# Two thirds of the kept convolution rows stored value by value, six half products ahead instead of eight, reciprocals between additions

## The chip, the cores and the metric

The kernel runs on one core of one Trainium2 chip. The metric is the time of one execution on the device, in microseconds; the figure compared is the median of several runs. Engine names follow the profile: PE multiplies matrices (PEld is its weight load), DVE does elementwise work, ACT does activations and copies, POOL and SP here mostly issue DMAs. PS is the matrix accumulator, eight banks of 128 x 512 floats.

## The reference, cut to what matters

One layer of a streaming encoder over 1024 prompt frames and 8 x 16 sample frames (T = 1152 rows, 1024 columns). Attention and recurrence come first; the change touches only the gated MLP behind them and the end of the program:

```python
h2 = rms_norm(x, norm_g[2])
gate, val = jnp.split(h2 @ w_up, 2, axis=-1)                  # w_up 1024 x 6144
gate_c, ffn_conv_new = causal_dwconv(gate, ffn_conv_h, ffn_conv_w, ffn_conv_b)   # width 3
f = (jax.nn.gelu(gate_c) * val) @ w_down                      # w_down 3072 x 1024
x = x + rms_norm(f, norm_g[3])
```

`ffn_conv_new` is an output too: the last two gate rows of the prompt stream and of each of the 8 sample streams, 18 rows of 3072 floats, in the arrays `ffn_conv_p` (2 rows) and `ffn_conv_s` (16 rows).

## The kernel before, in words

The program is written by hand, engine by engine; the order of the code is the order on each engine, and semaphores order the engines against each other. There is no planner.

The 3072 gate channels are 24 tiles of 128 (`FT`), two tiles to a group (`FG`), so 12 groups (`NG`). Every product is made three times, with high and low halves of its operands. For a tile, PE makes the gate product (PS banks 0 to 2) and the value product (banks 3 to 5) in `up_product`, 72 matrix multiplications each (L1570). ACT copies the gate to `gate_pad` (semaphore `gate_evac`), DVE copies the 18 kept columns to `ffn_state[:, j, :]` (L1481, L1482), convolves (`fconv_ready`), ACT applies gelu, DVE multiplies by the value (`f_ready`), ACT and DVE make the high and low halves `f_hi`, `f_lo` (`f_lo_ready`).

With both tiles of a group done, PE makes the down products, L1917: 18 products q of 128 rows x 512 columns (row tile t = q // 2, column half q % 2), each with a first half (tile 0 of the group, `[0]`) and a second half (tile 1, `[1]`), three matrix multiplications each. The first halves of q = 0 to 7 go ahead while `f_lo` of tile 1 is still being made; then their second halves; then q = 8 to 17 whole. Product q lies in bank (6 + q) % 8. DVE adds each to `f_acc` (`add_output`, L1508), semaphore `added`.

Weights come through SP's queue, half by half into the two slots of `raw` (L634, L638), are split by ACT (L1032) and DVE (L1138); the loads of the next group are issued as soon as a slot is free. POOL issues nothing between its last store of the first residual and the end of the program.

In the last group (`is_last`) PE also turns `ffn_state`, four tiles at a time, from 128 x 18 to 18 x 128 (`turn_states(c)`, c = 0 to 5, L1559): two of them after the gate product of tile 0, two after its value product, one after the gate product of tile 1, one after the last value product. They use banks 6 and 7; ACT copies each to 18 x 512 in `raw` or `gains` (`state_rows_out`, L1095), and POOL stores the rows with four DMAs (L817, L819).

The end: when both halves of row tile t are added, ACT squares and sums it and takes the root (L1127, L1129, semaphore `f_sq`); DVE takes the reciprocal (L1534) and multiplies by it and by the gain (`finish`). For t < 6 (`NACC`) that is one operation (L1536), and POOL adds the tile to the output in memory with an accumulating DMA (L812); for t = 6 to 8 it is two (L1542, L1543), and SP stores (L665). DVE's order is: additions 2t and 2t + 1, then `finish(t - 1)`. `step(...)` makes DVE wait for its own instruction's completion:

```python
def finish(t):
    dve.wait_ge(f_sq, t + 1)
    inv = stat[:, SS3 + t:SS3 + t + 1]
    step(dve.reciprocal(inv, inv))
```

Of the kernel before, what the change touches and what calls it, by code (L numbers as in the profile page):

```python
# [27 lines left out]
P = 128  # L28
# [24 lines left out]
NACC = 6  # L53
START = 3e38
# [181 lines left out]
def encoder_step(nc, i, o):  # L236
    with ExitStack() as ctx:
# [104 lines left out]
        state_rows_high = gains[0:18, 1, :]  # L342
# [142 lines left out]
        y_last = sem("y_last")  # L485
        ffn_turned = sem("ffn_turned")
# [183 lines left out]
        def _(pool):  # L670
# [137 lines left out]

            pool.wait_ge(x1_stored, 16 * NT)
            for t in range(NACC):  # L810
                pool.wait_ge(f_normed, t + 1)
                pool.dma_start(rows_of(yp, ys, t), f_acc[:, t, :], accum_op=ALU.add).then_inc(y_stored, 16)  # L812
                if t == 0:
                    pool.wait_ge(ffn_rows_ready, 6)
                    for c0, part in ((0, state_rows_low), (2048, state_rows_high)):
                        w = part.shape[1]
                        pool.dma_start(o["ffn_conv_p"].rearrange("l b k c -> (l b k) c")[:, c0:c0 + w], part[0:FH, :])\  # L817
                            .then_inc(stored, 16)
                        pool.dma_start(o["ffn_conv_s"].rearrange("l b k c -> (l b k) c")[:, c0:c0 + w], part[FH:18, :])\  # L819
                            .then_inc(stored, 16)  # L820
            pool.wait_ge(y_stored, 16 * NACC)
            pool.wait_ge(stored, 16 * 10)
# [3 lines left out]
        def _(act):  # L826
# [265 lines left out]
            def state_rows_out(c):  # L1092
                act.wait_ge(ffn_turned, c + 1)
                part, c0 = (state_rows_low, c * 512) if c < 4 else (state_rows_high, (c - 4) * 512)
                act.activation(part[:, c0:c0 + 512], PS[0:18, 6 + c % 2, :], ACT.Copy).then_inc(ffn_rows_ready, 1)  # L1095

            def ffn_group(g, more):
                for c in range(FG):
                    ffn_tile(g * FG + c, c)
                    if not more and c == 0:  # L1100
                        act.wait_ge(w_lo_ready, R_FFN + 6 * NG)
                        state_rows_out(0)
                        state_rows_out(1)
# [5 lines left out]
                    if not more and c == 0:  # L1109
                        state_rows_out(2)  # L1110
                        state_rows_out(3)
# [22 lines left out]
        def _(dve):  # L1134
# [396 lines left out]
            def finish(t):  # L1531
                dve.wait_ge(f_sq, t + 1)
                inv = stat[:, SS3 + t:SS3 + t + 1]
                step(dve.reciprocal(inv, inv))  # L1534
# [4 lines left out]
                dve.wait_ge(x1_loaded, 32)  # L1539
# [6 lines left out]
            for t in range(NT):  # L1546
                add_output(NG - 1, 2 * t)
                add_output(NG - 1, 2 * t + 1)
                if t >= 1:
                    finish(t - 1)  # L1550
            finish(NT - 1)


        @block.tensor
        def _(pe):
# [366 lines left out]
            def turn_states(c):  # L1922

                if c == 0:
                    pe.wait_ge(added, (NG - 1) * 18 + 18)
                if c >= 2:
                    pe.wait_ge(ffn_rows_ready, c - 1)
# [84 lines left out]
```

## Time and profile before

| | us |
|---|---|
| median of 3 runs | 1467.35 |
| the three runs | 1467.35, 1467.35, 1469.54 |
| profiled execution, its own time | 1469.04 |
| its span, first to last instruction | 1467.3 |
| PE busy in it | 1432.4 |
| DVE busy | 712.4 |
| ACT busy | 465.8 |
| POOL busy | 74.3 |

The span ends with the last store. What lies outside it, 1469.04 - 1467.3, is 1.7 us. The mean granted TensorE clock of the span is 0.994. A busy PE is not PE at its peak, since the matrix multiplications overlap; the chain of waits shows where PE sets the pace.

### The profile page before, as it was taken

What the parts mean: (1) busy time and instruction counts of PE and PEld (TensorE: products, weight loads), DVE (VectorE), ACT (ScalarE), POOL (GpSimd) and SP (SyncE); (2) the same over time, 40 slices, a digit from 0 to 9 for tenths busy, and PEclk for the clock granted to TensorE, in tenths of its full rate; (3) what the DMA queues carried; (4) which work ended last, traced back from release to release, by engine and by line L of the source; (5) the groups of instructions that cost most, each with busy time, mean ns of one, the idle gap of its engine ahead of it and who ended that gap; (6) DMA issues with size and microseconds to landing.
All of it is one profiled execution on the core that took longest, in us unless ns stands there. A gap on an engine that the chain in (4) does not pass through costs nothing.

```text
span 1467.3 us, 20742 instructions
## 1 busy us (share of the span) xinstructions
PE 1432.4 (98%) x8521; PEld 1301.8 (89%) x8521; DVE 712.4 (49%) x1199; ACT 465.8 (32%) x689; POOL 74.3 (5%) x127
## 2 busy tenths in 40 slices
PE   7999999989999999999999999999999999999996
PEld 6999978956677889999999999999999999999895
DVE  6415443177786545535353535344444435353528
ACT  6324434066575434222121212121212121212123
POOL 3000003021000020000000000000000000000001
PEclk9999999999999999999999999999999999999999
DMA  7122113135314224111110111111111111111107
GB/s 247 61 59 58 51 61 113 62 107 178 136 45 144 86 87 129 58 29 58 29 57 29 57 29 57 29 53 32 44 42 32 53 29 57 29 57 29 43 1 178
DMA packets 80813, 100.32 MB, mean 68 GB/s; under 512 B 4474, under 2 KB 64667, under 8 KB 80614
## 3 DMA queue, kind: packets, MB, share of 16 engines
q1 hardware_dynamic: 71608, 67.73, 15.4%
q0 software_dynamic: 9152, 31.84, 6.9%
q8 instruction: 39, 0.64, 0.2%
q14 instruction: 14, 0.11, 0.0%
HBM read 82.93 MB, written 16.62 MB: 68 GB/s over the span
## 4 chain that ended last, share of the span: by engine, by line
PE 95%; DVE 3%; ACT 1%; issue 1%; DMA 0%; SPq 0%; DVEq 0%; ACTq 0%
PE PS L1570 51%; PE PS L1917 19%; PE PS L1885 6%; PE PS L1650 5%; PE PS L1559 4%; PE PS L1725 3%; PE PS L1800 2%; PE PS L1594 2%; PE PS L1656 1%; PE PS L1842 1%; DVE f_acc L1508 1%; PE PS L1748 1%; PE PS L1815 1%; DVE f_acc L1536 1%; DMA x_in<-in_x_prompt 0%
## 5 line engine op out<-in xcount | busy, mean ns | idle before, releaser
L1570 PE MATMUL PS<-act_hi,w_hi 128*128 128x384 f32 x1152 | 208.7, 335 | 0.0
L1570 PE MATMUL PS<-act_hi,w_lo 128*128 128x384 f32 x1152 | 207.9, 334 | 0.0
L1570 PE MATMUL PS<-act_lo,w_hi 128*128 128x384 f32 x1152 | 207.9, 334 | 0.0
L1570 PEld LDWEIGHTS PS<-act_hi,w_hi 128*128 128x128 f32 x1152 | 200.6, 188 | 0.9
L1570 PEld LDWEIGHTS PS<-act_hi,w_lo 128*128 128x128 f32 x1152 | 200.4, 188 | 0.0
L1570 PEld LDWEIGHTS PS<-act_lo,w_hi 128*128 128x128 f32 x1152 | 200.4, 188 | 0.0
L1508 DVE TENSOR_TENSOR f_acc<-f_acc,PS 128x512 f32<-128x512 f32 x216 | 145.3, 686 | 76.8 <-PE PS L1917 76.8
L1917 PE MATMUL PS<-w_hi,f_lo 128*128 128x512 f32 x432 | 168.3, 390 | 0.0
L1917 PE MATMUL PS<-w_lo,f_hi 128*128 128x512 f32 x432 | 168.3, 389 | 0.0
L1917 PE MATMUL PS<-w_hi,f_hi 128*128 128x512 f32 x432 | 168.2, 389 | 0.0
L1032 ACT ACTIVATE w_hi<-raw 128x1024 fp32r<-128x1024 f32 x72 | 72.2, 1049 | 225.6 <-PE PS L1917 219.5
L1481 DVE COPY ffn_state<-gate_pad 128x2 f32 (+1 forms) x24 | 4.1, 170 | 202.8 <-ACT gate_pad L1082 202.8
L1138 DVE TENSOR_TENSOR w_lo<-raw,w_hi 128x1024 fp32r<-128x1024 f32 x78 | 92.2, 1219 | 12.8 <-ACT w_hi L1032 10.2
L1491 DVE TENSOR_TENSOR gate_pad<-PS,gate_conv 128x768 f32<-128x768 f32 x24 | 23.0, 958 | 154.2 <-PE PS L1570 152.8
L1917 PEld LDWEIGHTS PS<-w_hi,f_hi 128*128 128x128 f32 x432 | 81.1, 188 | 16.9 <-ACT gains L1095 0.4
L1917 PEld LDWEIGHTS PS<-w_hi,f_lo 128*128 128x128 f32 x432 | 81.1, 188 | 16.8
L1917 PEld LDWEIGHTS PS<-w_lo,f_hi 128*128 128x128 f32 x432 | 81.1, 188 | 16.6
L1079 ACT ACTIVATE gate_pad<-PS 128x768 f32<-128x768 f32 x24 | 19.5, 813 | 194.8 <-PE PS L1570 194.8
L1090 ACT ACTIVATE f_hi<-gate_pad 128x1152 fp32r<-128x1152 f32 x24 | 28.0, 1168 | 154.7 <-DVE gate_pad L1500 154.7
L1086 ACT ACTIVATE gate_conv<-gate_conv 128x1168 f32<-128x1168 f32 x24 | 28.4, 1182 | 97.9 <-DVE gate_conv L1487 97.9
L1570 PE MATMUL PS<-act_hi,w_hi_all 128*128 128x384 f32 x288 | 52.4, 336 | 0.0
L1570 PE MATMUL PS<-act_hi,w_lo_all 128*128 128x384 f32 x288 | 52.0, 334 | 0.0
(343 smaller groups left out, 1893.1 us busy)
## 6 DMA issues: line engine op xcount, KB each, us to landing
raw<-in_w_up SPq DMA_DIRECT2D x48, 512.0 KB, 4.6
raw<-in_w_down SPq DMA_DIRECT2D x24, 512.0 KB, 4.1
raw<-in_w_in SPq DMA_DIRECT2D x18, 512.0 KB, 4.5
x_in<-in_x_prompt SPq DMA_DIRECT2D x8, 512.0 KB, 3.9
raw<-in_w_out SPq DMA_DIRECT2D x8, 512.0 KB, 3.6
x_res<-in_x_prompt SPq DMA_DIRECT2D x8, 512.0 KB, 4.1
out_y_prompt<-x POOLq DMA_DIRECT2D x8, 512.0 KB, 5.1
out_y_prompt<-f_acc POOLq DMA_DIRECT2D x6, 512.0 KB, 8.3
```

The lines of the kernel that those rows point to most:

```text
L1032: act.activation(w_hi[:, k // 2, (k % 2) * 1024:(k % 2 + 1) * 1024], raw[:, k % 2, :], ACT.Copy)\
L1086: act.activation(gate_conv[:, :], gate_conv[:, :], ACT.Gelu_apprx_tanh).then_inc(gelu_ready, 1)
L1138: return dve.tensor_tensor(out, a, hi.bitcast(F32), ALU.subtract)
L1508: dve.tensor_tensor(acc, acc, PS[:, bank_of(q), :], ALU.add).then_inc(added, 1)
L1559: return pe.transpose(out, in_, ident[0:rows, 0:rows])
L1570: last = pe.matmul(PS[0:width, banks + c, 0:CW], w(wp, k), acts[ap][:, k, c * CW:(c + 1) * CW], start=(n == 0 and k == 0), stop=(n == 2 an ...
L1594: last = pe.matmul(bank_cols(t % 4, DH), acts[ap][:, k, t * P:(t + 1) * P], w0[wp][:, k, :], start=(m == 0 and k == 0), stop=(m == 2 and k ...
L1650: last = pe.matmul(bank_cols(b0 + c, width), acts[ap][:, k, t * P:(t + 1) * P], moving, start=(m == 0 and k == 0), stop=(m == 2 and k == K ...
L1725: last = pe.matmul(PS[:, 2 * s + b, 0:n_b * P], mix[rows, tile, q * P:(q + 1) * P], kt[rows, t, c0:c0 + n_b * P], start=not masked, stop=True,
L1800: last = pe.matmul(PS[64 * s:64 * s + 64, bank, 0:P], vals[:, k0 + b, HD * h:HD * (h + 1)], probs_t_of(2 * v + s)[:, b * P:(b + 1) * P], s ...
L1885: last = pe.matmul(PS[:, mixed_banks(t) + h, :], acts[ap][:, k, c0:c0 + P], wout_tile(wp, h, k), start=(m == 0 and k == 0), stop=(m == 2 a ...
L1917: last = pe.matmul(PS[:, bank_of(q), :], (f_hi, f_lo)[fp][:, k, t * P:(t + 1) * P], w, start=(k == 0 and m == 0), stop=(k == FG - 1 and m ...
```

## The change

Four edits, by part:

1. The kept columns of tiles 0 to 15 (`TURNED_FROM` = 4, of six groups of four tiles) are not turned any more. POOL gets a loop of eight turns, one for each of the MLP's groups 0 to 7: it waits for the convolution of both tiles and issues four DMAs that write `ffn_state` straight to the two outputs, where neighbouring values of one partition lie 3072 floats apart: 128 x 2 and 128 x 16 single values of 4 bytes for each tile. Tiles 16 to 23 are turned as before (c = 4 and 5), and POOL stores them with two DMAs where there were four.
2. PE loses `turn_states(0)` to `turn_states(3)` and the waits in them; ACT loses the four copies `state_rows_out(0)` to `(3)`.
3. In the last group six first halves go ahead (q = 0 to 5), then their six second halves, then q = 6 to 17 whole. The other groups keep eight.
4. DVE takes the reciprocal of row tile t - 1 between the additions 2t and 2t + 1 (a new semaphore `f_inverse` in place of the wait for its own completion), and the multiplication follows behind addition 2t + 1.

```diff
+            state_out = [o[name].rearrange("l b k (j p) -> p j (l b k)", p=P) for name in ("ffn_conv_p", "ffn_conv_s")]
+
+            def store_states(g):
+                pool.wait_ge(fconv_ready, g * FG + FG)
+                for c in range(FG):
+                    j = g * FG + c
+                    for dst, r0, r1 in ((state_out[0], 0, FH), (state_out[1], FH, 18)):
+                        pool.dma_start(dst[:, bass.ds(j, 1), :], ffn_state[:, bass.ds(j, 1), r0:r1],
+                                       allow_slow_non_contiguous=True).then_inc(stored, 16)
+
+            with pool.Fori(0, 2 * TURNED_FROM) as g:
+                store_states(g)
             pool.wait_ge(x1_stored, 16 * NT)
...
-                    pool.wait_ge(ffn_rows_ready, 6)
...
+                    pool.wait_ge(ffn_rows_ready, 6 - TURNED_FROM)
+                    for name, r0, r1 in (("ffn_conv_p", 0, FH), ("ffn_conv_s", FH, 18)):
+                        pool.dma_start(o[name].rearrange("l b k c -> (l b k) c")[:, 512 * TURNED_FROM:],
+                                       state_rows_low[r0:r1, 0:512 * (6 - TURNED_FROM)]).then_inc(stored, 16)
...
-                        state_rows_out(0)
-                        state_rows_out(1)
...
-            def finish(t):
+            def inverse(t):
                 dve.wait_ge(f_sq, t + 1)
                 inv = stat[:, SS3 + t:SS3 + t + 1]
-                step(dve.reciprocal(inv, inv))
+                return dve.reciprocal(inv, inv)
...
             for t in range(NT):
                 add_output(NG - 1, 2 * t)
+                if t >= 1:
+                    inverse(t - 1).then_inc(f_inverse, 1)
                 add_output(NG - 1, 2 * t + 1)
                 if t >= 1:
+                    dve.wait_ge(f_inverse, t)
...
                     finish(t - 1)
...
-                        if is_last and (c, half) == (0, 0):
-                            turn_states(0)
-                            turn_states(1)
-                        if is_last and (c, half) == (0, 1):
-                            turn_states(2)
-                            turn_states(3)
...
-                for q in range(8):
+                ahead = 6 if is_last else 8
+                for q in range(ahead):
...
                 pe.wait_ge(f_lo_ready, g * FG + FG)
-                for q in range(8):
+                for q in range(ahead):
                     down(g, q, [1])
-                for q in range(8, 18):
-                    pe.wait_ge(added, g * 18 + (18 + q - 7))
+                for q in range(ahead, 18):
+                    if q >= 8:
+                        pe.wait_ge(added, g * 18 + (18 + q - 7))
                     down(g, q, [0, 1])
```

PE in the last group, before: the rows are its four up products (three rows of 24 to a product), with the turns of `ffn_state` between them.

```order
L1570 MATMUL PS<-act_hi,w_lo 128x384 x24
L1559 MATMUL PS<-ident,ffn_state 18x128 x8
L1570 MATMUL PS<-act_hi,w_hi 128x384 x24
L1570 MATMUL PS<-act_lo,w_hi 128x384 x24
L1570 MATMUL PS<-act_hi,w_lo 128x384 x24
L1559 MATMUL PS<-ident,ffn_state 18x128 x8
L1570 MATMUL PS<-act_hi,w_hi 128x384 x24
L1570 MATMUL PS<-act_lo,w_hi 128x384 x24
L1570 MATMUL PS<-act_hi,w_lo 128x384 x24
L1559 MATMUL PS<-ident,ffn_state 18x128 x4
```

The same stretch of PE now, where L1570 has become L1585 and L1559 has become L1574.

```order
L1585 MATMUL PS<-act_hi,w_lo 128x384 x24
L1585 MATMUL PS<-act_hi,w_hi 128x384 x24
L1585 MATMUL PS<-act_lo,w_hi 128x384 x24
L1585 MATMUL PS<-act_hi,w_lo 128x384 x24
L1585 MATMUL PS<-act_hi,w_hi 128x384 x24
L1585 MATMUL PS<-act_lo,w_hi 128x384 x24
L1585 MATMUL PS<-act_hi,w_lo 128x384 x24
L1574 MATMUL PS<-ident,ffn_state 18x128 x4
```

Both rows of eight turns are gone; the turns behind the gate product of tile 1, and those behind the last value product, stay.

PE at the down products of the last group, before, with the semaphores that a row waits for: from the first half of product 5, which waits for `f_ready`, to the first second half, which waits for `f_lo_ready`.

```order
L1917 MATMUL PS<-w_hi,f_hi 128x512 [waits f_ready]
L1917 MATMUL PS<-w_lo,f_hi 128x512
L1917 MATMUL PS<-w_hi,f_lo 128x512
L1917 MATMUL PS<-w_hi,f_hi 128x512
L1917 MATMUL PS<-w_lo,f_hi 128x512
L1917 MATMUL PS<-w_hi,f_lo 128x512
L1917 MATMUL PS<-w_hi,f_hi 128x512
L1917 MATMUL PS<-w_lo,f_hi 128x512
L1917 MATMUL PS<-w_hi,f_lo 128x512
L1917 MATMUL PS<-w_hi,f_hi 128x512 [waits f_lo_ready]
```

The same place now (L1917 has become L1932), with the second row of a second half behind it.

```order
L1932 MATMUL PS<-w_hi,f_hi 128x512 [waits f_ready]
L1932 MATMUL PS<-w_lo,f_hi 128x512
L1932 MATMUL PS<-w_hi,f_lo 128x512
L1932 MATMUL PS<-w_hi,f_hi 128x512 [waits f_lo_ready]
L1932 MATMUL PS<-w_lo,f_hi 128x512
```

Six matrix multiplications (the first halves of products 6 and 7) have moved from ahead of product 0's second half to behind the six second halves.

DVE at the end, before: the first additions and the first two row tiles' finishing.

```order
L1508 TENSOR_TENSOR f_acc<-f_acc,PS 128x512 x4
L1534 RECIPROCAL stat<-stat 128x1
L1536 SCALAR_TENSOR_TENSOR f_acc<-f_acc,stat,gains 128x1024
L1508 TENSOR_TENSOR f_acc<-f_acc,PS 128x512 x2
L1534 RECIPROCAL stat<-stat 128x1
L1536 SCALAR_TENSOR_TENSOR f_acc<-f_acc,stat,gains 128x1024
```

The same rows now (L1508 has become L1514, L1534 L1540, L1536 L1545).

```order
L1514 TENSOR_TENSOR f_acc<-f_acc,PS 128x512 x3
L1540 RECIPROCAL stat<-stat 128x1
L1514 TENSOR_TENSOR f_acc<-f_acc,PS 128x512
L1545 SCALAR_TENSOR_TENSOR f_acc<-f_acc,stat,gains 128x1024
L1514 TENSOR_TENSOR f_acc<-f_acc,PS 128x512
L1540 RECIPROCAL stat<-stat 128x1
L1514 TENSOR_TENSOR f_acc<-f_acc,PS 128x512
L1545 SCALAR_TENSOR_TENSOR f_acc<-f_acc,stat,gains 128x1024
```

Each reciprocal has moved ahead of one addition; the first stands behind three additions where it stood behind four.

## Rows read from the trace of the kernel before

**Rows 1.** The page's head and its chain that ended last, by engine.
```profile
span 1467.3 us, 20742 instructions
...
PE 95%; DVE 3%; ACT 1%; issue 1%; DMA 0%; SPq 0%; DVEq 0%; ACTq 0%
```

**Rows 2.** Chain in order of time: start us, us, engine, line; a loop group, then the last.
```profile
1303.37 49.94 PE PS L1570 x288
1353.31 24.52 PE PS L1917 x108
...
1390.34 0.87 PE PS L1559 x8
...
1403.69 0.87 PE PS L1559 x8
...
1436.95 1.31 DVE f_acc L1508 x2
```

**Rows 3.** Timeline of PE, last group's down products: start us, duration, idle before.
```profile
1431.10 0.19 PEld L1917 LDWEIGHTS PS<-w_hi,f_hi 128*128 128x128 f32 x1 [0.41 <-ACT gains L1095]
...
1434.64 0.39 PE L1917 MATMUL PS<-w_hi,f_hi 128*128 128x512 f32 x1
...
1436.00 0.39 PE L1917 MATMUL PS<-w_hi,f_hi 128*128 128x512 f32 x1
```

**Rows 4.** Timeline of DVE and ACT, from the last f_lo to the first finish.
```profile
1432.81 1.36 DVE L1138 TENSOR_TENSOR f_lo<-gate_pad,f_hi 128x1152 fp32r<-128x1152 f32 x1 [1.23 <-ACT f_hi L1090]
...
1436.95 2.66 DVE L1508 TENSOR_TENSOR f_acc<-f_acc,PS 128x512 f32<-128x512 f32 x4 [2.78 <-PE PS L1917]
...
1438.28 1.06 ACT L1127 ACTIVATE square<-f_acc 128x1024 f32<-128x1024 f32 x1 [5.50 <-DVE f_acc L1508]
...
1439.79 0.16 DVE L1534 RECIPROCAL stat<-stat 128x1 f32<-128x1 f32 x1 [0.18 <-ACT stat L1129]
...
1439.99 1.29 DVE L1536 SCALAR_TENSOR_TENSOR f_acc<-f_acc,stat,gains 128x1024 f32<-128x1024 f32 x1
```

**Rows 5.** Timeline of DVE at the end: one row tile's period, and the last instruction.
```profile
1446.97 0.68 DVE L1508 TENSOR_TENSOR f_acc<-f_acc,PS 128x512 f32<-128x512 f32 x1
1447.57 0.15 DVE L1534 RECIPROCAL stat<-stat 128x1 f32<-128x1 f32 x1
...
1447.76 1.28 DVE L1536 SCALAR_TENSOR_TENSOR f_acc<-f_acc,stat,gains 128x1024 f32<-128x1024 f32 x1
...
1448.96 1.28 DVE L1508 TENSOR_TENSOR f_acc<-f_acc,PS 128x512 f32<-128x512 f32 x2
...
1464.20 0.69 DVE L1543 TENSOR_TENSOR f_acc<-f_acc,x_back 128x512 f32<-128x512 f32 x1
```

**Rows 6.** Timeline of DVE: two short copies, neither waiting, in the last group.
```profile
1418.43 0.17 DVE L1481 COPY ffn_state<-gate_pad 128x2 f32<-128x2 f32 x1 [10.35 <-ACT gate_pad L1082]
1418.51 0.17 DVE L1482 COPY ffn_state<-gate_pad 128x16 f32<-128x16 f32 x1
```

**Rows 7.** Timeline of POOL, and DMA issues (KB each, median us to landing): small pieces.
```profile
259.64 0.94 POOL L743 DMA_DIRECT2D out_fox_logf_p<-logf  x1 [3.07 <-DVE logf L1266]
260.58 0.56 POOL L745 DMA_DIRECT2D out_fox_logf_s<-logf  x1
...
out_fox_logf_p<-logf POOLq DMA_DIRECT2D x1, 16.0 KB, 3.5
out_fox_logf_s<-logf POOLq DMA_DIRECT2D x1, 2.0 KB, 3.4
```

**Rows 8.** Timelines of DVE, SP and ACT in one loop group, 707.6 to 782.1.
```profile
757.61 0.96 DVE L1491 TENSOR_TENSOR gate_pad<-PS,gate_conv 128x768 f32<-128x768 f32 x1 [6.54 <-PE PS L1570]
...
763.06 1.48 SPq L638 DMA_DIRECT2D raw<-in_w_down  x2
...
720.17 0.81 ACT L1079 ACTIVATE gate_pad<-PS 128x768 f32<-128x768 f32 x1 [9.11 <-PE PS L1570]
...
782.22 2.01 ACT L1032 ACTIVATE w_hi<-raw 128x1024 fp32r<-128x1024 f32 x2 [19.96 <-PE PS L1917]
```

More of the change, by code:

```diff
@@ L53 @@
 NACC = 6
+TURNED_FROM = 4
 START = 3e38
@@ L485, in encoder_step @@
         y_last = sem("y_last")
+        f_inverse = sem("f_inverse")
         ffn_turned = sem("ffn_turned")
@@ L813, in _ @@
                 if t == 0:
-                    pool.wait_ge(ffn_rows_ready, 6)
[L815 to L820, printed above, removed]
+                    pool.wait_ge(ffn_rows_ready, 6 - TURNED_FROM)
+                    for name, r0, r1 in (("ffn_conv_p", 0, FH), ("ffn_conv_s", FH, 18)):
+                        pool.dma_start(o[name].rearrange("l b k c -> (l b k) c")[:, 512 * TURNED_FROM:],
+                                       state_rows_low[r0:r1, 0:512 * (6 - TURNED_FROM)]).then_inc(stored, 16)
             pool.wait_ge(y_stored, 16 * NACC)
-            pool.wait_ge(stored, 16 * 10)
+            pool.wait_ge(stored, 16 * (8 + 4 * FG * TURNED_FROM))
         @block.scalar
@@ L1092, in state_rows_out @@
             def state_rows_out(c):
-                act.wait_ge(ffn_turned, c + 1)
-                part, c0 = (state_rows_low, c * 512) if c < 4 else (state_rows_high, (c - 4) * 512)
-                act.activation(part[:, c0:c0 + 512], PS[0:18, 6 + c % 2, :], ACT.Copy).then_inc(ffn_rows_ready, 1)
+                n = c - TURNED_FROM
+                act.wait_ge(ffn_turned, n + 1)
+                act.activation(state_rows_low[:, n * 512:(n + 1) * 512], PS[0:18, 6 + c % 2, :], ACT.Copy)\
+                   .then_inc(ffn_rows_ready, 1)
             def ffn_group(g, more):
@@ L1108, in ffn_group @@
                     ffn_hi(g * FG + c, c)
-                    if not more and c == 0:
-                        state_rows_out(2)
-                        state_rows_out(3)
                     if more:
@@ L1528, in _, with finish @@
             ffn_tiles(NG - 1, False)
-            def finish(t):
+            def inverse(t):
                 dve.wait_ge(f_sq, t + 1)
                 inv = stat[:, SS3 + t:SS3 + t + 1]
-                step(dve.reciprocal(inv, inv))
+                return dve.reciprocal(inv, inv)
+            def finish(t):
+                inv = stat[:, SS3 + t:SS3 + t + 1]
                 if t < NACC:
@@ L1547, in _ @@
                 add_output(NG - 1, 2 * t)
+                if t >= 1:
+                    inverse(t - 1).then_inc(f_inverse, 1)
                 add_output(NG - 1, 2 * t + 1)
                 if t >= 1:
+                    dve.wait_ge(f_inverse, t)
+                    if t - 1 == NACC:
+                        dve.wait_ge(x1_loaded, 32)
                     finish(t - 1)
+            inverse(NT - 1).then_inc(f_inverse, 1)
+            dve.wait_ge(f_inverse, NT)
             finish(NT - 1)
@@ L1954, in ffn_group @@
                     turn_states(5)
-                    pe.wait_ge(ffn_rows_ready, 5)
+                    pe.wait_ge(ffn_rows_ready, 5 - TURNED_FROM)
                 pe.wait_ge(w_lo_ready, g * 6 + (R_FFN + 6))
```

8 lines of the change are left out of this document (2 added, 6 removed).

## The prediction

> **What bounds the kernel now.** Three views, in this order. The page's chain by engine first [rows 1]: the reader is to see that the end of the program is a chain of PE work for 95% of the span and of DVE work for 3%, and that DMA has none of it. So an edit counts where it shortens that chain, and two of the four edits touch it only in the last 90 us. Then the chain in order of time [rows 2]: a loop group is 49.94 us of up products (four, so 12.485 us each) and 24.52 us of down products, with nothing between, 74.46 us in all. In the last group the chain has two rows more, eight turns of 0.87 us each, and at 1436.95 it goes over from PE to DVE and never comes back. Last the timelines of that end [rows 3 to 5]: PE makes first halves until 1436.00 although `f_lo` is ready at 1432.81 + 1.36 = 1434.17; DVE stands idle for 2.78 us until the first whole product, and then has one addition or finishing after the other up to 1464.20 + 0.69 = 1464.89. The span ends 2.4 us later, with the last store, which no edit touches.
>
> All sums below are made in that profiled execution (1469.04 us, of which 1467.3 are the span); it lies 1.69 us above the median of the three runs, so I take the difference and set it against 1467.35.
>
> **Edit 2, the turns taken out of PE.** Sixteen of 24 turns go, as two rows of eight, and both stand in the chain: 2 x 0.87 = 1.74 us [rows 2]. What would be late next? Nothing that I can see: in the loop the same four products run with no turn between them in 49.94 us, so the copies, the convolution and the multiplication between them keep up with products that follow at once. The two turns of four that stay keep their place and their waits; 0.41 us of PE idle at product 1, whose bank ACT must empty [rows 3], stays as well. The four ACT copies that go lie where ACT is idle; I count them as nothing. Bounds: 0 if something did cover the turns, 1.74 as the chain has it. Taken: 1.74.
>
> **Edit 3, six first halves ahead.** Products 6 and 7 have their first halves from 1434.64 to 1436.00 [rows 3], 1.36 us, behind the time at which `f_lo` is ready (1434.17, [rows 4]). Taken out from there, product 0's second half starts at 1434.64 (product 5's first half ends then, 0.47 us behind `f_lo`, so PE does not wait), and DVE's first addition comes at 1436.95 - 1.36 = 1435.59. PE's total is the same, so its last product ends when it did; the products from 6 on now come every 1.36 us, 2.72 a row tile, which is slower than DVE's period (below). That is no bound as long as PE is ahead: product 6 is there at about 1435.59 + 5 x 0.68 + 1.36 = 1440.3, and DVE wants it at 1442.8 by the periods below; over the five tiles up to t = 8 PE loses some 0.24 us each, 1.2 in all, of a lead of 2.5. So DVE sets the pace to the end.
>
> **Edit 4, the reciprocals.** It does two things. At the first tile it makes the 1.36 us smaller. Second addition done to reciprocal was 1439.79 - 1438.28 = 1.51 us (square, sum, root [rows 4]). In the new order the second addition ends at 1438.28 - 1.36 = 1436.92, the root is there at 1438.43, and DVE, which has only one more addition to do (until about 1437.6) where it had two, waits about 0.85 us in front of the reciprocal, with the fourth addition queued behind it. Nobody waits for that addition but the finishing. Then: reciprocal 1438.43, addition 0.08 later, multiplication 0.60 later, 1439.11; before, 1439.99. So edits 3 and 4 give 0.88 us there, not 1.36.
>
> At the tiles behind it the period shrinks. Before, from start to start: addition 0.60 (twice), reciprocal 0.19 (it must complete before the multiplication starts), multiplication 1.20: 2.59 us [rows 5]. Now the reciprocal has an addition behind it that doesn't wait for it. A short operation on DVE with nothing to wait for holds the next one for 0.08 us (starts at 1418.43 and 1418.51, busy 0.17 [rows 6]). So 0.60 + 0.08 + 0.60 + 1.20 = 2.48, 0.11 less, in seven periods (finishing of tile 0 to finishing of tile 7): 0.77 us. The root must be there in time: it comes 0.68 + 1.51 = 2.19 us behind the start of the earlier tile's second addition, and DVE gets to the reciprocal 0.60 + 1.20 + 0.60 = 2.40 us behind it, 0.21 us of slack, more for tiles 6 and 7. The trace of before has no reciprocal between additions, so the bounds are: still 0.19 a tile, gain 0; or 0.08, gain 0.77; if the root were later than its slack, all of the period hangs on ACT, and 0.1 us a tile more would take the gain back. I take 0.77: the copies are the nearest rows in kind, since the wait that made 0.19 has moved away. Tile 8 keeps its order and its wait.
>
> **Edit 1, the stores value by value.** Per tile 128 x 18 = 2304 pieces of 4 bytes, per group 4608, 288 on each of 16 engines, eight groups. POOL issues four DMAs a group. The nearest rows [rows 7]: a store of 1024 pieces of 16 bytes takes POOL 0.94 us and lands in 3.5 us, one of 128 pieces 0.56 and 3.4. Stretched to 2048 and 256 pieces that is about 1.4 and 0.6 us, 4 us of POOL in a group of 74.46 in which it has nothing else to do. The four stand behind the second convolution, at 757.61 - 6.54 = 751.07 in the group of [rows 8]. On the engines: 0.1 us for 56 pieces more on each is 2 ns a piece, 0.6 us a group; all 3.5 us put down to 64 pieces is 55 ns, 16 us a group. Both ends are hidden: the weights of the down product are asked for at 763.06 and ACT splits them at 782.22, after 19.96 us of idleness. So 0; and the two DMAs that POOL loses at the end are worth 0 too, because SP's last store ends the span. POOL's queue holds nothing behind the loop but the accumulating stores of the last 25 us, with 300 us between.
>
> **Sum.** 1.74 + 0.88 + 0.77 = 3.39 us off: 1467.35 - 3.39 = 1464.0 us (1465.65 in an execution like the profiled one).
>
> **Rivals.**
>
> A. The reciprocal still costs 0.19 us a tile. For it: every DVE row that waits for another DVE row shows such a gap, and the multiplication still names a semaphore. Against: that semaphore is long up. Then 1.74 + 0.88 - 0.11 = 2.5, that is 1464.8 us.
>
> B. The head start at the end is lost: PE's slower rhythm from product 6 on, or the first root, takes back 0.88 and 0.77. For it: DVE idles 0.85 us more at the first reciprocal and PE's lead is thin (2.5 us). Against: the steps above leave 1.3 us of lead at the last product. Then only the turns are left, 1465.6 us.
>
> C. Slower: the 4-byte pieces hold the DMA engines so long that weights come late. Place: every group from 0 to 7, the w_down loads at 763.06, 12 us behind the start of the stores. If the loads could not pass them at all, the stores would have 782.22 - 751.07 = 31 us, and some 10 more, because ACT's next work behind the two splits (2.01 us) is the gate copy at 720.17 + 74.46 = 794.63 [rows 8]. So it decides from about 41 us a group, 142 ns a piece, 2.6 times the upper end of the rows. At 150 ns it is 43.2 us, 2.2 us late eight times, 17.6 us: 1481.6 us. For it: nothing in the trace has 4-byte pieces, and there would be 36864 of them. Against: the loads would have to stand wholly behind them.
>
> The Trainium skill speaks for C: DMA: Bandwidth & Descriptors, "Rules for kernel authors", says that a last dimension with a stride becomes one descriptor for each element and should be rearranged to be contiguous, which the turns on PE did. By that rule the stores would be many and slow, and the time that of C. The trace, which has pieces of 16 bytes only, does not bear it out: 1024 of them landed in 3.5 us. The same page's table under "Bandwidth" gives about 10.5 ns a packet for its smallest transfer; an estimate by it is 288 x 10.5 ns = 3.0 us a group, hidden with room.
>
> **How the numbers follow.** The forecast 0.62, A 0.17, B 0.13, C 0.06, and 0.02 for something else on the slow side. What a measurement of this kernel can tell from no change is about 0.2%, 2.9 us: below 1464.4 is faster. The three runs before lie within 2.2 us, so the forecast, 0.5 us beyond that line, falls on the fast side in about 0.75 of its cases (0.47), A in 0.4 (0.07), B in 0.15 (0.02): faster 0.56. C and the rest are slower, 0.08; the same has 0.36. The range: 1462.8 (1.2 us below the forecast: half of the 2.2 us between runs) to 1467.0, which takes in A, B and as much scatter on that side; C and the far low end are left out.
>
> **What would show it.** In the changed kernel's chain of waits the two rows of 0.87 us must be missing; the idle time of DVE before the first addition must be 1.4 us instead of 2.78; about 0.85 us of idleness must stand before the first reciprocal; later periods of the end must be 2.48 us; PE must be unbroken through groups 0 to 7 at 74.46 us, with 32 stores of `ffn_state` landing within some 10 us each. Wrong makes it: a group longer than 74.46 (C); periods of 2.59 (A); additions at the end that wait for PE (B); or up products of the last group that no longer follow each other at once.

## The result, and the profile after

| | before, same runs | changed | ratio, 95% interval |
|---|---|---|---|
| first measurement | 1467.57 us (6 runs) | 1471.95 us (6 runs, 1469.05 to 1475.01) | 1.0027 [1.0017, 1.0037] |
| second | 1468.62 us (21) | 1464.92 us (10 runs, 1463.77 to 1467.76) | 0.9977 [0.9968, 0.9987] |
| third | 1468.25 us (25) | 1464.63 us (10 runs, 1463.93 to 1469.04) | 0.9978 [0.9969, 0.9988] |

The first is the measurement that the prediction was for: slower by 0.27%, outside the range. The other two were made later and are among the experiments; their ratio is the forecast's own, 1464.0 / 1467.35 = 0.9977. So two things are to be explained: the 8 us that lie between the measurements, each against its own kernel before (4.4 us above it, then 3.7 and 3.6 us below), and why the rest came out.

The profile below is of the first measurement's shortest run, 1469.05 us. First the page's head, the queue of the weights (packets, MB, share of 16 engines' time) and its chain by engine, which answer to [rows 1]:

```profile
span 1467.4 us, 20824 instructions
...
q1 hardware_dynamic: 71608, 67.73, 28.4%
...
PE 95%; DVE 3%; ACT 1%; issue 1%; DMA 0%; SPq 0%; DVEq 0%; ACTq 0%
```

The chain looks as before. What has changed is q1, the queue of the weights: it moves the same 71608 packets and the same 67.73 MB, but takes 28.4% of the engines' time; before it was 15.4%. The packets have not become more; each stands longer.

The chain in order of time (start us, us), which answers to [rows 2]:

```profile
607.69 24.52 PE PS L1932 x108
632.21 6.79 PE PS L1585 x39
...
639.06 43.35 PE PS L1585 x249
682.40 24.52 PE PS L1932 x108
...
781.73 4.53 PE PS L1585 x26
...
788.67 45.25 PE PS L1585 x260
833.92 24.52 PE PS L1932 x108
858.44 49.94 PE PS L1585 x288
...
1156.31 2.97 PE PS L1585 x17
...
1160.38 5.37 PE PS L1585 x30
...
1166.22 41.85 PE PS L1585 x239
1208.08 24.52 PE PS L1932 x108
...
1381.53 37.46 PE PS L1585 x216
...
1419.43 12.50 PE PS L1585 x72
```

The reader is to see two things. In the last group the 0.87 us rows are gone. And in the loop the unbroken 49.94 us of up products is broken in four of the groups: from one start of the down products to the next it is 74.71, 74.80, 76.72 and 76.30 us there and 74.46 in the others, 0.25 + 0.34 + 2.26 + 1.84 = 4.69 us too much. The breaks stand 3 to 9 us behind the start of a group's up products.

The end of DVE's timeline, which answers to [rows 4, 5]:

```profile
1437.56 1.98 DVE L1514 TENSOR_TENSOR f_acc<-f_acc,PS 128x512 f32<-128x512 f32 x3 [1.44 <-PE PS L1932]
1440.40 0.16 DVE L1540 RECIPROCAL stat<-stat 128x1 f32<-128x1 f32 x1 [0.86 <-ACT stat L1135]
1440.48 0.67 DVE L1514 TENSOR_TENSOR f_acc<-f_acc,PS 128x512 f32<-128x512 f32 x1
...
1443.52 1.28 DVE L1545 SCALAR_TENSOR_TENSOR f_acc<-f_acc,stat,gains 128x1024 f32<-128x1024 f32 x1
...
1445.97 1.28 DVE L1545 SCALAR_TENSOR_TENSOR f_acc<-f_acc,stat,gains 128x1024 f32<-128x1024 f32 x1
```

The idle time ahead of the first addition is 1.44 us where it was 2.78, the wait ahead of the first reciprocal 0.86 us, the next addition starts 0.08 us behind the reciprocal, and the period is 2.45 us where it was 2.59. This is the end that was forecast.

Where the loop goes wrong is seen in one group. POOL's second store of tile 1, SP's loads of the down weights, ACT's split of them and its next gate copy, and DVE's last additions of the group, by their timelines:

```profile
605.01 1.17 POOL L817 DMA_DIRECT2D out_ffn_conv_s<-ffn_state  x1
```
```profile
613.17 4.48 SPq L639 DMA_DIRECT2D raw<-in_w_down  x2
```
```profile
646.21 1.06 ACT L1042 ACTIVATE w_hi<-raw 128x1024 fp32r<-128x1024 f32 x1 [33.83 <-DMA raw<-in_w_down]
...
649.90 0.81 ACT L1089 ACTIVATE gate_pad<-PS 128x768 f32<-128x768 f32 x1
```
```profile
629.20 2.48 DVE L1514 TENSOR_TENSOR f_acc<-f_acc,PS 128x512 f32<-128x512 f32 x4 [5.78 <-PE PS L1932]
634.77 1.28 DVE L1514 TENSOR_TENSOR f_acc<-f_acc,PS 128x512 f32<-128x512 f32 x2 [3.09 <-remote]
```

And the same stretch by windows (PE, PEld, DVE, ACT, POOL busy; clock; DMA share; GB/s):

```profile
612.00:616.00 4.00, 4.00 (x20) 3.30 (x19) 2.74 (x3) 0.38 (x1) 0.00 (x0) 1.00 0.00 0
616.00:620.00 4.00, 4.00 (x19) 3.34 (x18) 3.48 (x6) 0.00 (x0) 0.00 (x0) 1.00 3.45 17
620.00:624.00 4.00, 4.00 (x19) 3.30 (x19) 2.77 (x5) 0.00 (x0) 0.00 (x0) 1.00 0.00 0
624.00:628.00 4.00, 4.00 (x20) 3.30 (x19) 0.00 (x0) 0.00 (x0) 0.00 (x0) 1.00 0.00 0
628.00:632.00 4.00, 4.00 (x19) 3.34 (x18) 2.48 (x4) 0.00 (x0) 0.00 (x0) 1.00 0.38 37
...
640.00:644.00 4.00, 4.00 (x25) 4.00 (x24) 0.00 (x0) 0.00 (x0) 0.00 (x0) 1.00 0.39 70
...
648.00:652.00 4.00, 4.00 (x25) 4.00 (x24) 2.35 (x6) 3.95 (x6) 0.00 (x0) 1.00 0.51 143
```

The window in which most of the same two loads came before, where they were asked for at 614.12:

```profile
616.00:620.00 4.00, 4.00 (x19) 3.33 (x18) 4.00 (x7) 0.00 (x0) 0.00 (x0) 1.00 0.64 220
```

The weights are asked for at 613.17 and split at 646.21, 33 us later. Until 628 hardly a byte arrives (0 GB/s in three windows, 17 in one), and from 628 to 648 they come at 37 to 70 GB/s, where one window before had 220. (A packet is counted whole in the window in which it starts, so a share can exceed 1: the 3.45 are packets that take long.) The traffic of the stores themselves is recorded only up to 608 (4 GB/s from 604 to 608, 0 from 608 to 612), so the loads are held when the engines no longer show anything of the stores. That it is the memory that is held, and not the way to it, is my reading. DVE stands still for 5.78 and 3.09 us, and the first of these is put down to PE, whose products come without a break until 632.21 (the chain above): PE's work was not what DVE waited for. Over the whole end of the program, from 560 on, the waits (us in all, times, longest):

```profile
ACT w_hi L1042 <- DMA raw<-in_w_down: 262.7, 18, 34.3
...
DVE f_acc L1514 <- remote: 21.0, 10, 4.5
...
PE PS L1585 <- issue: 3.1, 6, 1.1
```

Before, the first of them is 5.5 us (2 times, longest 4.0), and the others do not occur. "issue" is time in which an engine waited for nothing that the profile shows; "remote" is a wait that ended with a semaphore event for which the profile names no engine and no queue.

The account of this run: the program is 0.97 us earlier than before when the loop begins (607.69 for 608.66), loses 4.69 in the loop, and gains 1.77 in the last group's up products (1381.53 to 1431.93, 50.40 us; before 52.17) and 1.83 from there to the end of the span (35.47; before 37.30): +0.1 us, as the two spans say (1467.4 and 1467.3). The median run of the first measurement lies 2.9 us above this one; if its end gained the same 3.6 us, its loop lost 1471.95 - 1467.57 + 3.6 = 8.0 us (worked out, not traced).

### The profile page after: what moved, and what is told of

The parts are those of the page before. It is cut to its first block, busy times and chain, and to the rows that moved or that the text cites. A ratio compares the mean times of both kernels' runs of the same rounds, so it can differ in the third digit from the quotient of the medians.

```text
span 1467.4 us, 20824 instructions
## 1 busy us (share of the span) xinstructions
PE 1430.8 (98%) x8505; PEld 1300.7 (89%) x8505; DVE 706.8 (48%) x1199; ACT 465.2 (32%) x685; POOL 103.6 (7%) x157
## 3 DMA queue, kind: packets, MB, share of 16 engines
q1 hardware_dynamic: 71608, 67.73, 28.4%
## 4 chain that ended last, share of the span: by engine, by line
PE 95%; DVE 3%; ACT 1%; issue 1%; DMA 0%; SPq 0%; DVEq 0%; ACTq 0%
PE PS L1585 51%; PE PS L1932 19%; PE PS L1900 6%; PE PS L1665 5%; PE PS L1574 4%; PE PS L1740 2%; PE PS L1815 2%; PE PS L1609 2%; PE PS L1671 1%; PE PS L1857 1%; DVE f_acc L1514 1%; PE PS L1763 1%; PE PS L1830 1%; DMA x_in<-in_x_prompt 0%; DVE f_acc L1545 0%
## 5 line engine op out<-in xcount | busy, mean ns | idle before, releaser
L1585 PE MATMUL PS<-act_lo,w_hi 128*128 128x384 f32 x1152 | 208.6, 334 | 2.1 <-issue 2.1
L1585 PE MATMUL PS<-act_hi,w_hi 128*128 128x384 f32 x1152 | 208.8, 335 | 0.6 <-issue 0.6
L1585 PE MATMUL PS<-act_hi,w_lo 128*128 128x384 f32 x1152 | 208.3, 334 | 0.5 <-issue 0.5
L1585 PEld LDWEIGHTS PS<-act_lo,w_hi 128*128 128x128 f32 x1152 | 200.5, 188 | 2.4 <-issue 2.4
L1585 PEld LDWEIGHTS PS<-act_hi,w_hi 128*128 128x128 f32 x1152 | 200.8, 188 | 1.8 <-issue 0.9
L1585 PEld LDWEIGHTS PS<-act_hi,w_lo 128*128 128x128 f32 x1152 | 200.4, 188 | 1.2 <-issue 1.1
L1514 DVE TENSOR_TENSOR f_acc<-f_acc,PS 128x512 f32<-128x512 f32 x216 | 139.9, 684 | 107.9 <-PE PS L1932 85.7
L1932 PE MATMUL PS<-w_hi,f_lo 128*128 128x512 f32 x432 | 168.3, 390 | 0.0
L1932 PE MATMUL PS<-w_lo,f_hi 128*128 128x512 f32 x432 | 168.3, 389 | 0.0
L1932 PE MATMUL PS<-w_hi,f_hi 128*128 128x512 f32 x432 | 168.3, 389 | 0.0
L1932 PEld LDWEIGHTS PS<-w_hi,f_hi 128*128 128x128 f32 x432 | 81.1, 188 | 17.0 <-ACT raw L1105 0.4
L1932 PEld LDWEIGHTS PS<-w_hi,f_lo 128*128 128x128 f32 x432 | 81.1, 188 | 16.9
L1932 PEld LDWEIGHTS PS<-w_lo,f_hi 128*128 128x128 f32 x432 | 81.1, 188 | 16.5
L1096 ACT ACTIVATE gate_conv<-gate_conv 128x1168 f32<-128x1168 f32 x24 | 28.4, 1182 | 97.9 <-DVE gate_conv L1493 97.9
L1585 PE MATMUL PS<-act_hi,w_hi_all 128*128 128x384 f32 x288 | 52.4, 336 | 0.0
L1585 PE MATMUL PS<-act_hi,w_lo_all 128*128 128x384 f32 x288 | 52.0, 334 | 0.0
```

The source lines that it names most:

```text
L1096: act.activation(gate_conv[:, :], gate_conv[:, :], ACT.Gelu_apprx_tanh).then_inc(gelu_ready, 1)
L1514: dve.tensor_tensor(acc, acc, PS[:, bank_of(q), :], ALU.add).then_inc(added, 1)
L1585: last = pe.matmul(PS[0:width, banks + c, 0:CW], w(wp, k), acts[ap][:, k, c * CW:(c + 1) * CW], start=(n == 0 and k == 0), stop=(n == 2 an ...
L1932: last = pe.matmul(PS[:, bank_of(q), :], (f_hi, f_lo)[fp][:, k, t * P:(t + 1) * P], w, start=(k == 0 and m == 0), stop=(k == FG - 1 and m ...
```

## The experiments

The theory: writing single values of 4 bytes, so that those of neighbouring partitions touch each other in memory, holds up the memory for some 35 us a group. Rival one: it is the number of pieces. Rival two: the stores have nothing to do with it, and the end edits or a disturbance do. Each ratio is against the kernel before on the same chip.

**The change without its loop of stores.**

```diff
-            with pool.Fori(0, 2 * TURNED_FROM) as g:
-                store_states(g)
```

> The changed kernel without its loop of value-by-value stores (the kept rows of tiles 0 to 15 are not written at all). Theory W, the 4-byte writes hold up the memory and with it the engines in groups 0 to 7: the whole loss goes, and the end's gain of 3.4 to 3.6 us stands, 1464.0 us, every loop group 74.46 us, no idle time of PE put down to issue. Rival E, the edits of the end cost what was lost: as the changed kernel, about 1472 us.

1464.56 us, 0.9973 [0.9963, 0.9983]. All groups take 74.46 us, PE has no issue wait, and the weights are there:

```profile
ACT w_hi L1040 <- DMA raw<-in_w_down: 5.3, 2, 4.1
```

Without the stores nothing is lost. And PE's issue waits go with them: in the stretch from 560 on they stand in ten of the eleven traces of kernels that store touching values, and in none of the nine others, the kernel before among them.

**The kernel before, with the stores added** (to a scratch tensor of 18 x 3072).

```diff
+                    for r0, r1 in ((0, FH), (FH, 18)):
+                        pool.dma_start(state_out[:, bass.ds(j, 1), r0:r1], ffn_state[:, bass.ds(j, 1), r0:r1],
```

> The kernel before with nothing but the value-by-value stores added, in the same layout into a scratch array in memory, beside its own turns and row stores. Theory W: the changed kernel's loss alone, 1472 less 1464, so 1475 us with several us of scatter, groups 0 to 7 longer than 74.46 us. Rival E: no change, 1467.5 us.

1498.96 us, 1.0211 [1.0196, 1.0227]: far worse than the changed kernel, with PE waiting 19.1 us in all for "issue". The late weights are about the same (239.7 us in all). That raised the question of where the stores go, below.

**The end edits alone** (edits 3 and 4 in the kernel before).

```diff
+                if t >= 1:
+                    inverse(t - 1).then_inc(f_inverse, 1)
...
+                ahead = 6 if is_last else 8
```

> The kernel before with the two edits of the end alone (six first halves ahead, reciprocals between additions), all turns in place. By the prediction's terms 0.88 + 0.77 = 1.65 us off, 1465.8 us; by the changed kernel's trace 1.8, 1465.7 us. Rival E: slower than before.

1467.46 us, 0.9994 [0.9985, 1.0003]: 1.4 us less than before, near the expected, but the interval holds no change. Inconclusive by itself; that the end came out is shown by the traces.

**The stores issued tile by tile** instead of two tiles at a time.

```diff
-            with pool.Fori(0, 2 * TURNED_FROM) as g:
-                store_states(g)
+            with pool.Fori(0, 4 * TURNED_FROM) as j:
+                pool.wait_ge(fconv_ready, j + 1)
```

> The changed kernel with the stores of each tile issued behind that tile's own convolution, so the same 36864 pieces come in 16 lots of 2304 where there were 8 of 4608. Theory W with a hold that grows with the lot: a lot keeps the memory some 20 us instead of 40, weights and engines have time between, and most of the loss goes, 1464 to 1467 us. W with a cost per piece whatever the lot: as the changed kernel, about 1472 us.

1518.02 us, 1.0352 [1.0319, 1.0385], and not the 1464 to 1467 us expected. The chain of its profiled run (1500.12 us, the shortest) in order of time:

```profile
591.86 43.83 DMA raw<-in_w_up
...
763.65 27.95 DMA raw<-in_w_up
```

Two more such rows follow, at 917.08 and 1067.37. Now the loads of the up weights, which are asked for just behind the first tile's convolution, are held too, and these have no cover: rival C of the prediction, at another load.

**The same pieces, 64 bytes apart** (scratch 16 x 128 x 18 x 16, one float of each 16 written): as many pieces, of the same size.

```diff
-                        pool.dma_start(dst[:, bass.ds(j, 1), :], ffn_state[:, bass.ds(j, 1), r0:r1],
+                        pool.dma_start(state_scr[bass.ds(j, 1), :, r0:r1, 0:1].rearrange("j p b o -> p j (b o)"), ffn_state[:, bass.ds(j, 1), r0:r1],
```

> The changed kernel with the same 36864 pieces of 4 bytes, written to a scratch array in which each stands 64 bytes from the next (the kept rows of tiles 0 to 15 do not reach the outputs). Theory W1, the memory is held because writes of 4 bytes from different partitions fall into the same short stretch of memory one after the other: no hold, 1464.5 us as without the stores. Theory W2, each 4-byte write costs by itself wherever it lands: as slow as the changed kernel or the stores alone, 1472 to 1495 us.

1465.09 us, 0.9979 [0.997, 0.9989]. The waits for the down weights, the weights' queue, and the DMA issues of the 32 stores (KB each, median us to landing):

```profile
ACT w_hi L1044 <- DMA raw<-in_w_down: 5.3, 2, 4.0
```
```profile
q1 hardware_dynamic: 71608, 67.73, 15.5%
```
```profile
state_scratch<-ffn_state POOLq DMA_DIRECT2D x16, 1.0 KB, 2.0
state_scratch<-ffn_state POOLq DMA_DIRECT2D x16, 8.0 KB, 5.8
```

36864 pieces of 4 bytes cost no time, and the loads of the down weights land in 4.2 us (median) where it was 4.1 before. Rival one falls.

**Wide pieces** (scratch 16 x 128 x 18: each partition writes its 2 and 16 values in one run).

```diff
+            state_scr = nc.dram_tensor("state_scratch", [4 * TURNED_FROM, P, 18], F32, kind="Internal").ap()
```

> The changed kernel with the same bytes by the same 32 DMAs, but written as 8 and 64 contiguous bytes a partition (4096 pieces for 36864) into a scratch array (the kept rows of tiles 0 to 15 do not reach the outputs). Theory W, W1 or W2: the pieces are the cost, so 1464.5 us and weights that land in 4 to 5 us. Rival P, POOL's loop and its DMA issues are what disturbs: as the changed kernel, 1472 us.

1465.45 us, 0.9983 [0.9974, 0.9993]; waits for the down weights 5.4 us, their loads land in 4.3 us. No loss either.

**Half by value** (`TURNED_FROM` = 2, so four groups of stores and eight turns back on PE).

```diff
-TURNED_FROM = 4
+TURNED_FROM = 2
```

> The changed kernel with tiles 0 to 7 stored by value and 8 to 23 turned (8 turns of four tiles more on PE than with none: two rows of 0.44 us for the tiles 8 to 15 come back, 0.87 us). Theory W: half the groups carry stores, so half the loss of some 7.5 us: 1464.5 + 0.9 + 3.7 = 1469.1 us. If the loss were in the end of the program or in one group only: 1465.4 or 1472.8 us.

1465.84 us, 0.9984 [0.9975, 0.9993]; 3.3 us less than expected. Against the 1464.56 us without stores it is 1.3 us more, 0.87 us of which are the turns that came back, so the stores of four groups cost hardly anything here. The weights are waited for 100.6 us, 8 times: twice ahead of the loop, as before, and in three of the four groups with stores (31.5, 31.2 and 31.7 us for the first of each two loads). In the fourth POOL issues the second tile's stores 29 us behind the first's, and ACT does not wait for the weights. PE has one issue wait in the profiled run, 2.2 us.

**16 bytes apart, and one partition's values 8 bytes apart.** The first writes one float of each four, 4 partitions in a stretch of 64 bytes; in the second the values of one partition lie together and no other partition writes among them.

```diff
+            state_scr = nc.dram_tensor("state_scratch", [18, 4 * TURNED_FROM, P, 4], F32, kind="Internal").ap()
```
```diff
+            state_scr = nc.dram_tensor("state_scratch", [4 * TURNED_FROM, P, 18, 2], F32, kind="Internal").ap()
```

> The changed kernel with the same 36864 pieces, written to a scratch array row by row as before but 16 bytes apart, so that four partitions' values fall into 64 bytes where sixteen did (the kept rows of tiles 0 to 15 do not reach the outputs). Theory W1 with a stretch of 64 bytes: a hold of a quarter to a half, w_down weights some 5 to 10 us late to land, hidden behind ACT's 20 us, 1464.5 to 1466 us. If the stretch is 16 bytes or less: no trace of a hold, landing 4 us. If pieces in the same 512 bytes or row were enough: as the changed kernel.

> The changed kernel with the same 36864 pieces of 4 bytes, written to a scratch array in which the 18 values of one partition stand 8 bytes apart, and partitions 144 bytes apart (the kept rows of tiles 0 to 15 do not reach the outputs). Eight pieces share 64 bytes, but nearly all of them come from one partition, through one DMA engine. If writes of different engines into one stretch are what holds the memory: no hold, 1464.5 us. If any small writes into one stretch do: a hold of about half the changed kernel's, the w_down weights late by 10 us or more.

1464.02 us, 0.9968 [0.9957, 0.998], and 1464.37 us, 0.9973 [0.9963, 0.9983]; down weights 5.7 and 5.6 us, q1 at 18.7% and 17.1%. The loads of the down weights (KB each, median us to landing; 4.1 before), first 16 bytes apart, then one partition's values together:

```profile
raw<-in_w_down SPq DMA_DIRECT2D x24, 512.0 KB, 11.1
```
```profile
raw<-in_w_down SPq DMA_DIRECT2D x24, 512.0 KB, 11.0
```

So the hold is there in both, some 7 us a load, and the 20 us that ACT stands idle cover it: none of it is in the time. It does not take values of other partitions in between: the second has a hold without them. What raises the 7 us to 29 (33 less 4), the distance of 4 bytes or the number of partitions that write into one stretch, these two don't separate.

**The changed kernel again, twice.**

> The changed kernel itself once more, beside the three others. If the memory's hold costs the same wherever the run is: 1472 us (1469 to 1475). If it was the chip that made the stores alone cost 30 us: near 1495 us here.

> The changed kernel a third time. Theory (the 4-byte stores hold the memory for some 35 us a group, which delays the weights always, and PE's instructions only by chance of where things lie): w_hi waits for in_w_down some 240 us in all as in both earlier measurements, and the time is anywhere from 1464 to 1472 us. Rival (the first measurement was a disturbance, the kernel is simply faster): 1464 to 1465 us and no issue wait of PE in the loop.

1464.92 and 1464.63 us, ratios in the table above. The second measurement's trace, waits and chain:

```profile
ACT w_hi L1042 <- DMA raw<-in_w_down: 244.8, 18, 32.6
...
DVE f_acc L1514 <- remote: 7.5, 3, 3.9
```
```profile
607.87 24.52 PE PS L1932 x108
632.39 49.94 PE PS L1585 x288
682.34 24.52 PE PS L1932 x108
```
```profile
646.70 1.06 ACT L1042 ACTIVATE w_hi<-raw 128x1024 fp32r<-128x1024 f32 x1 [0.44 <-DMA raw<-in_w_down]
...
649.08 0.81 ACT L1089 ACTIVATE gate_pad<-PS 128x768 f32<-128x768 f32 x1
```
```profile
657.41 0.96 DVE L1497 TENSOR_TENSOR gate_pad<-PS,gate_conv 128x768 f32<-128x768 f32 x1 [2.40 <-PE PS L1585]
```

These rows are the heart of it. The weights are as late as in the first measurement, 32.6 us at the worst, and PE's groups are unbroken at 74.46 us. So late down weights cost nothing here. They come later than the 41 us at which rival C lets them cost: the second convolution of the group ends at 601.37, ACT begins with the second half of the weights 45.3 us behind it, and its gate copy at 649.08 is 4.2 us behind the product that it copies (632.39 + 12.485). But DVE's multiplication by the value, further on, still has 2.40 us to wait for PE, of 6.54 us before [rows 8]; PE loses nothing. What cost time in the first measurement is that PE itself was held. The third measurement's trace has the same late weights (225.5 us in all), 0.5 us of issue waits of PE, and two groups that are 0.4 and 0.5 us longer than 74.46.

**The stores to scratch, at five places.** All are the changed kernel with the stores sent to a scratch tensor in the outputs' own layout.

```diff
-                        pool.dma_start(dst[:, bass.ds(j, 1), :], ffn_state[:, bass.ds(j, 1), r0:r1],
+                        pool.dma_start(scr_out[:, bass.ds(j, 1), r0:r1], ffn_state[:, bass.ds(j, 1), r0:r1],
```

> The changed kernel with its stores by value sent, in the same layout (rows of 3072 floats, values of neighbouring partitions 4 bytes apart), to a scratch array instead of the outputs (the kept rows of tiles 0 to 15 do not reach the outputs). If the place in memory decides how long the engines are held, as it may have in the stores alone: near 1495 us. If not: as the changed kernel beside it.

> The changed kernel with the value-by-value stores sent to a scratch tensor, 64 KB behind its beginning; the outputs' first two thirds stay unwritten. Theory (the place within one scratch tensor doesn't matter, any place shared with the program's own traffic does): 1490 to 1500 us like the stores at its beginning, with PE issue waits of some 20 us. Rival (the beginning of the scratch tensor lies beside something that PE or DVE fetch): under 1475 us.

> The same with the stores 32 MB behind the beginning of the scratch tensor. Theory (what counts is what else lies in the same part of the memory): far from everything that the kernel reads or fetches, 1464 to 1467 us, no issue wait, but the weights as late as ever (some 240 us of w_hi waits) if the lateness comes of the writing alone. Rival (scratch is slow as such, wherever): 1490 us or more.

> The value-by-value stores go to scratch, 32 MB + 64 KB behind its beginning; the outputs' first two thirds stay unwritten. Theory (the low part of the address decides, what lies at the same distance within 32 MB shares something): about 1470 us as 64 KB behind the beginning, PE issue waits of 6 us or less. Rival (the 64 KB place was cheap by what lies beside it, or by accident): 1490 to 1497 us as at 32 MB, issue waits of 20 us and more. In both the weights are late by some 33 us a load.

> The same 1 MB behind the beginning. Theory (the low part of the address decides, and round distances share it): 1490 to 1497 us as at the beginning and at 32 MB. Rival (any shift by less than some MB helps): 1470 us or less. The weights late by some 33 us a load in both.

| place in the scratch tensor | us | ratio | PE on issue, us | down weights waited for, us |
|---|---|---|---|---|
| beginning | 1496.81 | 1.0174 [1.0146, 1.0201] | 21.4 | 244.2 |
| 64 KB on | 1470.09 | 1.0012 [1.0002, 1.0022] | 6.4 | 223.2 |
| 1 MB on | 1486.89 | 1.0107 [1.007, 1.0144] | 13.4 | 239.7 |
| 32 MB on | 1496.75 | 1.0194 [1.0177, 1.0211] | 19.1 | 239.8 |
| 32 MB + 64 KB on | 1469.43 | 1.0006 [0.9994, 1.0018] | 4.1 | 224.2 |

The last two columns are of the profiled runs, which took 1502.09, 1477.68, 1486.22, 1493.26 and 1472.11 us, and the issue waits are not the whole of what PE loses: in the first of these they are 21.4 us of some 37 (span 1500.5 us, for 1463.0 in the second measurement). The waits of the 32 MB place:

```profile
ACT w_hi L1045 <- DMA raw<-in_w_down: 239.8, 16, 36.2
...
PE PS L1588 <- issue: 11.0, 8, 2.9
...
PE PS L1935 <- issue: 8.1, 6, 2.1
```

The rule "far from everything is harmless" fell with the 32 MB place. As far as five places show it, the low part of the address decides: a shift of 64 KB is worth 26.7 us at the beginning (the two runs on two chips) and 27.3 us at 32 MB (on one chip), while 32 MB alone change nothing. The 1 MB place lies nearer to the expensive ones, though below the 1490 us expected. The longest wait for the down weights is 31.7 to 37.5 us at every place; only the time in which PE is held moves. The outputs' own place is the loader's choice and is not in the traces, so that the first measurement had a bad one is my reading and not shown; its chip is not on record either, so that the chip made the difference is not excluded. What it is that PE waits for I could not tell. The trace records loads of instructions (queues q8 and q14), and they are held too: in the first measurement one of 8 KB is under way for 12 us from 616 on, where before none takes more than 1.5 us. But from 710 to 1380 none is recorded at all, and the breaks of three of the four groups lie there. So these are not what PE waits for there; a semaphore's way, or a fetch that leaves no record, stays open.

**A version without the stores**: all 24 turns on PE behind its last product, where PE has nothing else to do, into free banks; ACT copies them between its last squares, SP stores the rows; the end edits as in the change.

```diff
+            pe.wait_ge(fconv_ready, FT)
+            for c in range(6):
+                turn_states(c)
```

> No stores by value: the kernel before with the two edits of the end, and all 24 turns behind the last down product, into banks whose additions are done, copied by ACT behind the squares of row tiles 7 and 8 and stored from SP's queue ahead of the last row tile. PE loses 1.74 us of turns as in the changed kernel, and the two turns of four with it (0.44 us ahead of the last value product, 0.4 us behind it): 1464.5 - 0.85 = 1463.6 us. Rival: the copies delay the last square, or the stores of the rows end later than the last row tile, up to 2 us of it given back, 1465.6 us.

> No value-by-value stores, all 24 turns on PE behind the last product, the rows stored from SP, with the end edits. Theory: 1464.6 us as in the first measurement, within 1 us, wherever the changed kernel of the same call lies, and no wait of PE for issue in the loop. Rival (the amount goes with the chip and not with the stores): it moves together with the changed kernel of this call.

1464.62 us, 0.9974 [0.9964, 0.9984], and 1465.94 us, 0.9978 [0.9969, 0.9988]; no issue waits of PE in either trace. It gives what the change gives at its best, and has no stores that could take it back. Where both ran side by side it is no faster than the changed kernel (1465.94 and 1464.63 us), so it doesn't beat it there; what it has is that nothing in it depends on a place in memory.

## Why the prediction was wrong, point by point

**Edit 2, the turns.** 1.74 forecast; the last group's up products are 1.77 us shorter. Right.

**Edits 3 and 4.** 0.88 + 0.77 = 1.65 forecast; 1.83 measured from the last up product to the end. The steps came as written: 1.4 and 1.44 us, 0.85 and 0.86, 0.08 and 0.08. The period is 2.45 us, not 2.48, which over seven periods is about the difference. Rivals A (period 2.59) and B (head start lost) did not happen.

**Edit 1, "Both ends are hidden ... So 0".** This is the step that failed. It bounded a group's stores by 0.6 to 16 us, from stores of 16-byte pieces, and let them end before ACT wants the weights. The held stretch is over twice that upper end: weights asked for at 613.17 come at 646, 41 us behind the last store's issue, where an unhindered load takes about 4. The rows of before could not show it. Their 16-byte pieces touch as well (`logf` goes out as rows of four floats, neighbouring partitions in neighbouring rows), and 1024 of them landed in 3.5 us: touching alone is not it. Nor is it the number: the experiment with pieces 64 bytes apart lands in 5.8 us, inside the forecast of 10. What counts is how pieces of 4 bytes lie, here those of 16 partitions in every 64 bytes, and no row has such. The step went by the size and the number of the pieces alone.

The rest of that sentence held, by more than was worked out: the late weights stay hidden (second and third measurement), though they take more than the 41 us that rival C gave them. C took ACT's gate copy for the limit, but 4.2 us of delay there cost PE nothing, so its price of 17.6 us at 43.2 us a group was wrong. C as it was written, late weights in PE's chain, did not happen in the changed kernel; tile by tile it did. That the second and third measurement came out at the forecast is in part luck: the hold that the forecast put at nothing was there, and happened to cost PE nothing or about 1 us. What the prediction had no term for is that while the memory is held, PE and DVE can be held as well, with no weights in question. It costs nothing to 8 us at the outputs, and some 4 to 32 us in the scratch tensor (the table's differences from before, 0.4 to 28.5 us, and the 3.6 us that the end gains). The range, 1462.8 to 1467.0, rested on a cost of 0 for this edit, and left out what lay beyond it.

The Trainium skill's rule in DMA: Bandwidth & Descriptors, "Rules for kernel authors", that a strided last dimension becomes one descriptor for each element and is to be made contiguous, warned of these stores, and I set it aside by a row that did not show the case. Its reason, the number of descriptors, is not what the runs show: as many single elements, 16 or 64 bytes apart, cost no time.

## What to carry to other kernels

Before a store is called hidden, look at how its pieces lie against each other in memory, not only at their number and size: 4-byte values of neighbouring partitions that touch made the loads of weights some 29 us late in a group here, the same values 16 bytes apart 7 us, and 64 bytes apart or in runs nothing. A transfer that loads memory can cost an engine that waits for no data, so "its consumer has slack" is not enough; look for "issue" and "remote" waits that were not there. And where a time may hang on a tensor's place in memory, one measurement is one draw: measure again elsewhere.

## What the runs showed of the hardware

- 4-byte writes of neighbouring partitions into touching places hold other transfers: the down weights' loads took about 33 us instead of 4, at 0 to 17 GB/s until 628 and 37 to 70 GB/s behind that, where a window of before has 220.
- The same writes with 64 bytes from one to the next do not: those loads land in 4.2 us (median), 4.1 before. With 16 bytes, or with one partition's values 8 bytes apart, they land in 11.1 and 11.0 us; that is covered, and ACT's wait is 5.7 and 5.6 us in all.
- 1024 touching pieces of 16 bytes landed in 3.5 us [rows 7]; what they did to other loads no row shows.
- How much PE is held meanwhile differs by the written address, at five places of a scratch tensor: 4.1 to 6.4 us of issue waits at two places 64 KB off a round one, 13.4 to 21.4 us at the beginning, 1 MB and 32 MB.
